# Semaphores of a hybrid layer cleared once per part, and not after every phase

## What was changed

The semaphores of a closed phase are gathered in a list. Only a `Tools` that was made with `last=True` clears what the list holds and lets the engines meet. All phases of the two parts, scoring and the last choice too, are made with `last=False`; the holder of the scores (`half` in `layer`), which closes at the end of each part, the front, the last stage and the layer keep `last=True`. The meeting at the end of each block stays as it is. A semaphore is not given to another phase until it has been cleared, so the phases of one part have different ones.

```diff
 class Tools:
-    taken = {}
+    taken, used = {}, {}
 
-    def __init__(self, nc, ctx):
-        self.nc, self.ctx, self.sems = nc, ctx, []
+    def __init__(self, nc, ctx, last=True):
+        self.nc, self.ctx, self.sems, self.last = nc, ctx, [], last
         ctx.callback(self.close)
 
     def close(self):
-        if self.sems:
-            self.nc.clear_and_free_semaphores(self.sems)
+        self.used[self.nc] = self.used.get(self.nc, []) + self.sems
+        if self.last and self.used[self.nc]:
+            self.nc.clear_and_free_semaphores(self.used.pop(self.nc))
             self.nc.all_engine_barrier()
...
# in project, delta_rule, latent_attention, out_project, score_and_choose and choose:
-        t = Tools(nc, ctx)
+        t = Tools(nc, ctx, last=False)
...
# in place and layer, where the Tools holds buffers and no semaphores:
-        self.buf = Tools(nc, ctx).sb("w_blocks", [P, 2, KD, WCOLS])
+        self.buf = Tools(nc, ctx, last=False).sb("w_blocks", [P, 2, KD, WCOLS])
...
-                    m = Tools(nc, tokens)
+                    m = Tools(nc, tokens, last=False)
...
-                        keep["sT"] = (Tools(nc, conv).sb("sT", [P, QC, TP]) if part else
+                        keep["sT"] = (Tools(nc, conv, last=False).sb("sT", [P, QC, TP]) if part else
```

## What the kernel has to compute

```python
h = jnp.concatenate([meta, x], axis=1)                     # 528 x 1024
hn = rms_norm(h, attn_norm)
qkv_raw, z, b, a, cq, ckv, kpe = jnp.split(hn @ w_in, split_at, axis=-1)
y_gdn = gdn_mixer(qkv_raw, z, b, a, ...)                   # gated delta rule, 8 heads of 64
y_mla = mla_mixer(cq, ckv, kpe, ...)                       # latent attention, 8 heads
h = h + jnp.concatenate([y_gdn, y_mla], axis=-1) @ w_out
h = h + peer(rms_norm(h, ffn_norm), w_pq, sub_keys, expert_u, expert_v)
return h[:, N_META:]

# peer: per token, 8 heads choose 16 of 16384 experts each by two lists of 128 keys
h = jnp.einsum('ped,pd->pe', expert_u[eb], xb)
return jnp.einsum('pe,ped->pd', jax.nn.gelu(h) * gb, expert_v[eb])
```

## The kernel as it stood

| | |
|---|---|
| median of 3 runs | 2112.36 us (2106.11 to 2112.71) |
| the profiled execution: its time | 2107.64 us |
| its span in the trace | 2105.7 us |
| granted TensorE clock, mean | 0.877 |
| busy: PE, DVE, POOL, ACT | 77%, 61%, 31%, 29% |
| meetings with a clear ahead of them | 14 |
| first part | 0 to 555 us |
| second part | 555 to 1682 us |
| last stage | 1682 to 2105 us |

### Its profile

How to read it: one execution, slowest core, us unless ns; L and a number is a source line. 1 busy time by engine, 2 the same in 40 slices (tenths; PEclk the granted TensorE clock), 3 DMA queues, 4 the chain that set the end, 5 groups by cost and what they waited for, 6 DMA issues and landing times. The chain is left out here.

```text
span 2105.7 us, 20076 instructions
## 1 busy us (share of the span) xinstructions
PE 1630.1 (77%) x6227; PEld 1004.9 (48%) x6227; DVE 1274.8 (61%) x2916; ACT 611.2 (29%) x1673; POOL 653.4 (31%) x526
## 2 busy tenths in 40 slices
PE   7968856898588986869458779867778756887877
PEld 6668734677255543757235557523333222332332
DVE  4246744126699547899587566977666544555553
ACT  2122232112255423233447413322323211111111
POOL 0000000002133324344144334433444264545551
PEclk9959985599799998989778889989999989999998
DMA  4200000235799978576578799879999799999996
GB/s 160 85 1 1 1 31 0 70 135 224 295 395 389 394 277 331 223 297 256 213 275 327 277 377 394 343 328 422 421 421 417 328 413 421 420 420 420 421 421 282
DMA packets 88213, 596.31 MB, mean 283 GB/s; under 512 B 11269, under 2 KB 14469, under 8 KB 16953
## 3 DMA queue, kind: packets, MB, share of 16 engines
q0 software_dynamic: 73728, 536.90, 63.2%
q1 hardware_dynamic: 13240, 57.46, 7.5%
q10 hardware_dynamic: 1152, 0.81, 0.1%
HBM read 593.04 MB, written 2.10 MB: 283 GB/s over the span
## 5 line engine op out<-in xcount | busy, mean ns | idle before, releaser
L200 POOL DMA_INDIRECT ring<-in_expert_uv,idx x352 | 451.8, 1284 | 1210.9 <-DVE gates L1441 503.8
L291 PE MATMUL acc<-ring,diag 128*128 128x512 f32 x1120 | 550.8, 641 | 122.6 <-ACT diag L274 114.9
L243 DVE CUSTOM_DVE_ANT_0 ring<-ring,y 128x1024 f32<-128x1024 f32 x352 | 419.9, 1222 | 120.6 <-DMA ring<-in_expert_uv,idx 118.9
L291 PEld LDWEIGHTS acc<-ring,diag 128*128 128x128 f32 x1120 | 220.5, 204 | 405.7 <-issue 403.8
L1697 PE MATMUL acc<-big_ring,big_diag 128*128 128x512 f32 x640 | 313.9, 649 | 101.9 <-ACT big_diag L1684 101.8
L1661 DVE CUSTOM_DVE_ANT_0 big_ring<-big_ring,y 128x1024 f32<-128x1024 f32 x160 | 195.7, 1226 | 184.2 <-DMA big_ring<-in_expert_uv,stage 184.2
L1697 PEld LDWEIGHTS acc<-big_ring,big_diag 128*128 128x128 f32 x640 | 129.2, 207 | 286.5 <-issue 152.9
L1642 POOL DMA_INDIRECT big_ring<-in_expert_uv,stage x160 | 198.5, 1241 | 177.1 <-PE acc L1697 144.6
L265 ACT ACTIVATE acts<-dots 128x2 f32<-128x2 f32 x176 | 35.6, 202 | 394.7 <-DVE dots L243 332.1
L1495 PE MATMUL key_banks<-xnT,w_blocks 128*128 128x256 f32 x512 | 119.4, 388 | 1.6 <-DVE xnT L1540 1.6
L1495 PEld LDWEIGHTS key_banks<-xnT,w_blocks 128*128 128x128 f32 x512 | 98.2, 196 | 18.4 <-issue 3.3
(11 more groups left out here) (310 smaller groups left out, 1942.4 us busy)
## 6 DMA issues: line engine op xcount, KB each, us to landing
w_blocks<-in_w_in SPq DMA_DIRECT2D x18, 1024.0 KB, 8.5
w_blocks<-in_w_pq SPq DMA_DIRECT2D x16, 1024.0 KB, 5.7
w_blocks<-in_w_out SPq DMA_DIRECT2D x8, 1024.0 KB, 6.9
ring<-in_expert_uv,idx POOLq DMA_INDIRECT x352, 9.9
big_ring<-in_expert_uv,stage POOLq DMA_INDIRECT x160, 27.3
h<-in_x SPq DMA_DIRECT2D x4, 512.0 KB, 6.4
keysT<-in_keysT SPq DMA_DIRECT2D x2, 1024.0 KB, 4.8
out<-h SPq DMA_DIRECT2D x4, 512.0 KB, 3.8
```

Source lines behind the costliest of these rows:

```text
L200: pool.indirect_dma_start(self.ring[:, k, :], None, self.uv, row).then_inc(self.full[k], 16)
L243: dve.tensor_tensor_reduce(out=self.ring[:, k, 0:D], in0=self.ring[:, k, 0:D], in1=self.xn[:, tt, :], scale=1.0, scalar=0.0, op0=ALU.mult, ...
L291: mm = pe.matmul(self.acc[:, a * 512:(a + 1) * 512], self.diag[:, m % DRING, :], self.ring[:, k, D + a * 512:D + (a + 1) * 512], start=ins ...
```

## Forecast, written ahead of the run

Idle borders between phases were taken to lie on the path that sets the end. From the 2112.4 us median it took 2.6 us, chosen between 2.2 and 3.7 us, and another 1 us: 2108.8 us, range 2102 to 2115 us.

## Measured

New time over old: 0.9965, so close to no change.

| | before | after |
|---|---|---|
| median of 15 executions | 2111.23 us (2104.96 to 2118.08) | 2104.00 us (2099.47 to 2107.05) |
| ratio, 95% interval | | 0.9965 [0.9954, 0.9976] |
| profiled execution | 2107.64 us | 2099.84 us |
| its span | 2105.7 us | 2098.0 us |
| its mean granted TensorE clock | 0.877 | 0.875 |

The kernel became faster by 0.35%, 7.4 us of 2111, with an interval of 5.1 to 9.7 us. Forecast were 2108.8 us and 2.6 us of gain. The changed kernel has its `all_engine_barrier` of the close at line 90 and its clear at line 89; in the phases all lines are two further down.

What follows compares the result with a forecast made beforehand.

Steps and rivals of the forecast that it cites:

- Borders are idle time on the path that sets the end: Between phases: all five engines stand idle, 282.89 to 284.11 us at one border, so shortening this stretch shortens the kernel.
- Nine of fourteen meetings go: At the phase borders: 14 meetings before, five left (end of each part, front, last stage, layer), so nine go.
- a bare meeting at 0.24 us: At the nine closings: SyncE's drain to release, less some 7 ns per cleared semaphore, leaves about 0.24 us per meeting.
- The clears are moved and not saved: At the nine closings: 223 semaphores, about 1.6 us at 7 ns each, are cleared later in longer lists.
- its 2.2 us for the meetings: At the nine closings: nine bare meetings at 0.24 us each save 2.2 us.
- its 3.7 us for the most: At the nine closings: saving of up to 3.7 us if one longer clear cost no more than a short one.
- The phases themselves take as long as before: Inside the phases: the forecast counted no gain there, only savings at the borders; other phase starts were named as a danger.
- The row transfers of the second part take a little back: Second part: borders 0.3 us shorter leave row transfers less time to run ahead, so a little may come back.
- The kernel before stands near the low end of its times: Whole kernel: its profiled execution took 2107.6 us against a median of 2112.4 us, so the centre is lowered by 1 us.
- The strongest way to the other side: First part: phases start at other moments against the granted clock or fetch instructions elsewhere; 0.4% slower, 2120 us; slower had 0.07.
- the case that had 0.24: Whole kernel: faster by over 0.3%, chance 0.24; within 0.3% had 0.69 and slower had 0.07.

## Afterwards

### Why the prediction was right in its kind and too small in its size

**The main cause.** Nine closings of a phase stopped the five engines for nothing but a clear and a second meeting. They took 5.17 us, each counted from SyncE's release at the end of the block to its release from the last meeting of the close, and the two longer clears at the ends of the parts took back 0.73 and 0.54 us: 3.9 us of the measured 7.4 us (interval 5.1 to 9.7 us). That such stretches lie on the path was shown by two doses. With eight meetings at each of the nine closings the stretches were 25.4 us longer than in the changed kernel, and the time 26.4 us. With eight clears for each of the nine they were 20.1 us longer than in the kernel before, and the time 20.5 us.

**The rest is inside the phases, and its cause is not shown.** It is not scatter alone: the changed kernel measured 0.9965 [0.9954, 0.9976] and, a second time, 0.9967 [0.9952, 0.9982], where the stretches give 0.9982; the change in the second part alone measured 0.9968 [0.9950, 0.9987] where they give 0.9989. Two of these intervals end within 0.0002 of what the stretches give, so it is the three together that speak. It is neither the semaphores' numbers (the kernel before with the changed kernel's numbers measured 0.9998) nor the clears (with all clears back and only the meetings away the ratios were 0.9940 and 0.9956, for 0.9974 by the stretches). Another placing of the code isn't ruled out by a run that moved the code alone. With the stretches taken off, the mean times were 2102.0 us before (75 executions, standard error 0.4 us) and 2098.9 us changed (24, 0.5 us), 3.1 us apart. With nothing at the nine closings but one meeting each they were 2100.1 us, and with eight 2100.3 us (standard errors 1.0 and 1.5 us). With both a clear and a meeting there, they were 2102.2 us with the changed kernel's numbers and 2101.9 us with eight clears (1.2 us each), and with clears and no meetings 2096.8 us (1.0 us). The two kernels with meetings and no clears stand between the other groups by less than the scatter allows to tell, so it isn't settled how much of the rest hangs on the meetings.

**What the clock accounts for.** The timed executions had a mean granted TensorE clock of 0.8766 and 0.8767 in the changed kernel, 0.8765 with the second part alone, and 0.8783 and 0.8766 with clears and no meetings, against 0.8741, 0.8742 and 0.8739 in three lots of the kernel before, 0.8743 in it with the changed kernel's numbers and 0.8743 with one meeting put back. In time at the half clock, 0.8741 is 2 x 0.1259 x 2108 = 531 us and 0.8766 is 2 x 0.1234 x 2101 = 519 us, so 12 us less. Over the ten profiled executions the summed length of the phases rises by 0.25 us with each microsecond that they have at the half clock (correlation 0.67), by which 12 us are an estimated 3 us. But that line is drawn across different kernels. With each of 146 timed executions compared with the mean of its own kernel in its own lot, 0.001 less clock costs 0.61 us (standard error 0.11 us), and so 0.0025 is an estimated 1.5 us. About 2 of the 3.5 us then have no account. The two profiled executions of the result go the other way altogether: the changed kernel's had the lower clock, 0.875 against 0.877, and its phases were still 3.8 us shorter.

**What stays open.** The clock was never changed by itself, and why its mean rises when the second meetings go isn't shown either. It doesn't follow the number of meetings evenly: one meeting put back has the clock of the kernel before, and eight took it to 0.872, which is 544 us at the half clock, but 22 us of that lay in the closings themselves in its profiled execution, against 3 us in the changed kernel's. In the phases were then an estimated 6 us more than in the changed kernel, and they took 1 us longer, with a scatter of 2 us. Phases also differ from one execution to the next without the clock: the projection of the first part had the full clock throughout in all ten traces and took 93.4 to 97.4 us. The Trainium skill's page "TensorE: Matmul & The Clock Gate", Part 1, says that TensorE is throttled by default and that activity releases it to 2.4 GHz. The means of the timed executions agree in sign, with less idle time and a higher clock (0.8741 before, 0.8766 changed), and the two profiled executions do not.

**Point by point.**

- *Borders are idle time on the path that sets the end.* Right: 25.4 us more of meetings cost 26.4 us, and 20.1 us more of clears 20.5 us.
- *Nine of fourteen meetings go.* Right: the changed kernel has five.
- *The term of the sum that was mis-sized: a bare meeting at 0.24 us.* It was read from SyncE's drain to its release, in a row that gives tenths. SyncE reaches that drain only 0.09 us after the block's release (283.307 to 283.398 us). A meeting put back alone took 0.332 us, each of nine times. The nine meetings are 3.0 us and not 2.2.
- *The clears are moved and not saved.* Right for their larger part. Each clear has a price of its own beside that by semaphore: 50 semaphores took 0.305 us and 9 took 0.088, so 5.3 ns for each semaphore and 0.04 us for the clear, and GpSimd drains ahead of it as well. The prediction put 7 ns on each semaphore and nothing on the clear, and so held 1.6 us for moved where 1.27 us came back. The nine stretches had 2.2 us beside their meetings, so the clears gave 0.9 us. The forecast of 2.6 us was no sum: it lies between its 2.2 us for the meetings and its 3.7 us for the most, and no row led to the 0.4 us. By the stretches it is 3.0 + 0.9 = 3.9 us, above that most.
- *The phases themselves take as long as before.* This step failed, and the larger error lies here: 3.5 us, by the measurement. The prediction named the granted clock only as a danger, for a loss that no row spoke for, and its mean went the other way; it accounts for an estimated 1.5 of the 3.5 us, and the cause of the rest stays open.
- *The row transfers of the second part take a little back.* Not seen: the second part alone gained more than its stretches.
- *The kernel before stands near the low end of its times.* The centre was lowered by 1 us for its profiled execution of 2107.6 us. Over 15 executions its median was 2111.2 us, 1.1 us under the 2112.4 us of three, so the size came out; that one execution gave it was luck. The whole distance from 2108.8 to 2104.0 us is thus the gain that was too small.
- *The strongest way to the other side, a slower kernel by 0.4% through the clock or the fetch of instructions.* It didn't come.
- The measured 2104.0 us lies in the range of 2102 to 2115 us. The odds were placed badly: 0.69 stood on a change within 0.3%, and the gain was 0.35%, the case that had 0.24, though the interval reaches down to 0.24%.

### What to carry to other kernels

Measure a meeting from one release of an engine to the next, and not from its drain: here that is 0.33 us for the meeting, and 0.45 to 0.75 us with a clear of 9 to 50 semaphores. Where each phase has semaphores of its own until the part ends, the clear needs no meeting behind it: GpSimd clearing after every phase with nobody waiting gave 0.9940 and 0.9956, against 0.9965 and 0.9967 for one long clear at the end of a part, whose stretches are 1.5 us longer. Side by side on one chip the two differed by 1.4 us in the median, which is within the scatter. And when a removed wait is a few tenths of a per cent, take several timed executions of each kernel with their clocks, since one trace of each showed 4.2 us in a single phase, and the same phase took 238.8 us in the second trace of the changed kernel against 237.0 us in the first.

### What was not expected of the hardware

- A single meeting of five engines cost the same at all nine closings, 0.331 to 0.332 us. In rows of eight, eleven of the 72 took longer, 0.36 to 0.77 us; why isn't shown.
- A range clear of 50 semaphores holds GpSimd for 0.305 us, and repeated clears of it came every 0.48 us.
- The mean granted clock of executions of one kernel scatters by some 0.003, and yet its mean moved by 0.0025 (60 executions against 24) with a change that touched no matmul.
